# Last experts of the first expert layer in another order, attention's weights under other waits

**Profile.** How to read it: one execution, slowest core, us unless ns; L and a number is a source line. 1 busy time by engine, 2 the same in 40 slices (tenths; PEclk the granted TensorE clock), 3 DMA queues, 4 the chain that set the end, 5 groups by cost and what they waited for, 6 DMA issues and landing times.

```text
span 2205.8 us, 29168 instructions
## 1 busy us (share of the span) xinstructions
PE 1963.3 (89%) x12678; PEld 1026.0 (47%) x12678; DVE 725.9 (33%) x1460; ACT 260.6 (12%) x453; POOL 75.6 (3%) x52
## 2 busy tenths in 40 slices
PE   7999977666667688899999888999999999999998
PEld 5789842222222256477767555334343433333332
DVE  4485543333233356410343474001111122121112
ACT  2241111111111115301000001000000000000000
POOL 0034000000000000000000030000000000000000
PEclk9999988788787789999999998999999999999999
DMA  6201279999999842043433002999999999999997
GB/s 235 110 7 42 91 308 430 431 430 430 430 431 431 341 195 115 31 203 130 186 142 130 0 1 104 432 430 430 431 430 430 431 426 424 431 429 429 426 431 307
DMA packets 51285, 645.12 MB, mean 292 GB/s; under 512 B 8240, under 2 KB 10544, under 8 KB 12368
## 3 DMA queue, kind: packets, MB, share of 16 engines
q1 hardware_dynamic: 51152, 643.17, 69.3%
HBM read 642.10 MB, written 1.05 MB: 292 GB/s over the span
## 4 chain that ended last, share of the span: by engine, by line
PE 78%; DMA 11%; DVE 7%; issue 3%; ACT 2%; SPq 0%; POOLq 0%; POOL 0%; DVEq 0%; ACTq 0%
PE ps L857 75%; DMA slot<-in_moe_w_up 10%; PE ps L1489 1%; DVE xn L2327 1%; PE ps L866 1%; DVE hact L2327 1%; DVE hT L2327 1%; DVE dense_part L3442 1%; PE ps L1606 0%; ACT hact L1925 0%; DVE sg L2327 0%; DVE Rf L2587 0%; DVE xn L2331 0%; ACT hT L1925 0%; DMA x_sb<-in_x 0%
## 5 line engine op out<-in xcount | busy, mean ns | idle before, releaser
L857 PE MATMUL ps<-slot,xgT 128*32 128x512 f32 (+2 forms) x2368 | 398.5, 655 | 64.8 <-issue 39.7
L857 PE MATMUL ps<-hT,slot 128*128 128x256 f32 (+1 forms) x1408 | 312.2, 384 | 2.4 <-DVE hT L2327 2.4
L857 PEld LDWEIGHTS ps<-hT,slot 128*128 128x128 f32 (+1 forms) x1408 | 268.7, 191 | 47.3 <-issue 6.8
L857 PEld LDWEIGHTS ps<-slot,xgT 128*32 128x32 f32 (+2 forms) x2368 | 126.3, 130 | 326.4 <-issue 314.4
L857 PE MATMUL ps<-slot,xgh 128*64 128x512 f32 x1120 | 258.0, 603 | 6.7 <-DMA slot<-in_moe_w_up 6.1
L857 PE MATMUL ps<-slot,hTs 128*64 128x512 f32 (+2 forms) x1232 | 253.5, 596 | 0.6 <-DVE hTs L2917 0.6
L857 PEld LDWEIGHTS ps<-slot,hTs 128*64 128x64 f32 (+2 forms) x1232 | 80.4, 132 | 166.4 <-issue 166.4
L857 PEld LDWEIGHTS ps<-slot,xgh 128*64 128x64 f32 x1120 | 77.2, 138 | 150.7 <-issue 144.2
L857 PE MATMUL ps<-slot,hT 128*128 128x512 f32 (+1 forms) x320 | 140.1, 593 | 3.0 <-ACT hT L1925 3.0
L1925 ACT ACTIVATE sgx<-ps 64x512 f32<-64x512 f32 (+2 forms) x56 | 33.2, 593 | 717.6 <-PE ps L857 717.6
L2327 DVE TENSOR_TENSOR hsb<-ps,sgx 64x512 f32<-64x512 f32 (+2 forms) x56 | 38.8, 694 | 232.3 <-ACT sgx L1925 135.0
(11 more groups left out here) (395 smaller groups left out, 1684.4 us busy)
## 6 DMA issues: line engine op xcount, KB each, us to landing
slot<-in_moe_w_down SPq DMA_DIRECT2D x88, 2048.0 KB, 18.6
slot<-in_moe_w_up SPq DMA_DIRECT2D x88, 2048.0 KB, 17.7
slot<-in_moe_w_gate SPq DMA_DIRECT2D x88, 2048.0 KB, 15.1
slot<-in_dffn_w_gate SPq DMA_DIRECT2D x7, 2048.0 KB, 7.5
slot<-in_dffn_w_up SPq DMA_DIRECT2D x7, 2048.0 KB, 13.0
slot<-in_dffn_w_down SPq DMA_DIRECT2D x7, 2048.0 KB, 7.5
slot<-in_w_in_tiles SPq DMA_DIRECT2D x6, 2048.0 KB, 8.2
slot<-in_att_w_in SPq DMA_DIRECT2D x3, 2048.0 KB, 12.5
```

The lines of the kernel that those rows point to most:

```text
L857: return nc.tensor.matmul(o, l, r, start=start, stop=stop)
```

**Timings so far.**

- time, median of 3 runs: 2207.52 us (2205.67 to 2208.55)
- span of the profiled execution: 2205.8 us
- PE busy: 1963.3 us (89%)
- DVE busy: 725.9 us (33%)
- ACT busy: 260.6 us (12%)
- DMA moved: 645.12 MB, mean 292 GB/s
- chain that ended last: PE 78%, DMA 11%, DVE 7%, issue 3%

**Task.**

```python
N_EXPERTS = 32
TOP_K = 2
D_EXPERT = 512
...
    def expert_block(args):
        xb, e = args
        return (jax.nn.silu(xb @ w_gate[e]) * (xb @ w_up[e])) @ w_down[e]
...
    out = jax.ops.segment_sum(ys * row_w[:, None].astype(ys.dtype), row_tok, num_segments=n_tok)
```

**Patch.** Expert 31's gate and up products are made right behind those of expert 29, ahead of the turning of expert 29's hidden rows. Then follow expert 29's turn and down product, expert 30's gate and up products, expert 31's turn, expert 30's turn, and the two down products, 30 and 31. Expert 31's turned rows get a tile of their own, `hTl`. ScalarE and VectorE follow the same order, and so does the ring. Attention's load `a1` (slot 2) waits for one down product fewer, and `p1` (slot 5) for all of them.

```diff
--- before.py
+++ after.py
@@ -352,6 +352,7 @@
         yq = sb("yq", [P, D], stack=ffn)
         selTq = sb("selTq", [P, T], stack=ffn)
         hTq = sb("hTq", [P, 4, QUART], stack=ffn)
+        hTl = sb("hTl", [P, 4, QUART], stack=ffn)
         slot += [sb(f"slot{i}", [P, KT, FC], stack=ffn) for i in (6, 7)]
         hact_ = hact[:, :, :, :].rearrange("p a b c -> p (a b c)")
         gq, uq = hact_[0:QUART, 0:FC], hact_[0:QUART, FC:2 * FC]
@@ -645,14 +646,21 @@
                 stages = [(("x", 0), 2)]
                 for e in range(N_E1):
                     g, j = e // 4, e % 4
-                    stages.append((("hid", e), 1))
+                    if e < N_E1 - 1:
+                        stages.append((("hid", e), 1))
                     if j == 0 and g:
                         stages.append((("z", g - 1), 4))
                     if j == 1:
                         stages.append((("selT", g), 1))
                     if j == 2 and g + 1 < self.groups:
                         stages.append((("x", g + 1), 2))
-                    stages += [(("hT", e), 1), (("y", e), 1)]
+                    if e == N_E1 - 3:
+                        stages.append((("hid", N_E1 - 1), 1))
+                    if e == N_E1 - 2:
+                        stages.append((("hT", N_E1 - 1), 1))
+                    if e < N_E1 - 1:
+                        stages.append((("hT", e), 1))
+                    stages.append((("y", e), 1))
                 stages.append((("z", self.groups - 1), 4))
                 self.ring = Ring(psum, self.filled, self.emptied, stages)
 
@@ -788,10 +796,10 @@
 
             load("a3", a["att_w_latent"], gu_read, N_E1)
             load("a0", a["att_w_in_2"][0])
-            load("a1", a["att_w_in_2"][1], down_read, N_E1)
+            load("a1", a["att_w_in_2"][1], down_read, N_E1 - 1)
             load("a2", a["att_w_in_2"][2])
             load("p0", a["att_w_out_2"][0])
-            load("p1", a["att_w_out_2"][1])
+            load("p1", a["att_w_out_2"][1], down_read, N_E1)
             sp.wait_ge(mixed, 3)
             sp.dma_start(wq_up[:], a["att_w_q_up_2"][0].rearrange("(t p) n -> p t n", p=P)).then_inc(up_in, 16)
             sp.dma_start(wkv_up[:], a["att_w_kv_up_2"][0]).then_inc(up_in, 16)
@@ -1598,9 +1606,9 @@
                                       q == 0, q == KT // 2 - 1)
                     last.then_inc(ring.filled, 1)
 
-                def turn_hidden(e):
-
-                    pe.wait_ge(m.hid_ready, e + 1)
+                def turn_hidden(e, n):
+
+                    pe.wait_ge(m.hid_ready, n)
                     o = ring.claim(pe, ring.at["hT", e])
                     for f in range(4):
                         last = nc.tensor.transpose(o[:, f * QUART:f * QUART + QUART], hq[:, f * P:f * P + P],
@@ -1615,7 +1623,7 @@
                     for q in range(2):
                         for i in range(4):
                             f = q + 2 * (i // 2)
-                            last = mm(o[QUART * i:QUART * i + QUART, :], hTq[:, f, :],
+                            last = mm(o[QUART * i:QUART * i + QUART, :], (hTq if e < N_E1 - 1 else hTl)[:, f, :],
                                       w[:, f, (i % 2) * 512:(i % 2) * 512 + 512], q == 0, q == 1)
                     last.then_inc(ring.filled, 1)
 
@@ -1635,7 +1643,7 @@
                         last = nc.tensor.transpose(o[:, t * P:t * P + P], sel[:, g % 2, t, :], ident)
                     last.then_inc(ring.filled, 1)
 
-                for e in range(N_E1):
+                for e in range(N_E1 - 2):
                     g, j = e // 4, e % 4
                     hidden(e)
                     if j == 0 and g:
@@ -1644,8 +1652,15 @@
                         turn_choice(g)
                     if j == 2 and g + 1 < m.groups:
                         gather_quad(g + 1)
-                    turn_hidden(e)
+                    if e == N_E1 - 3:
+                        hidden(N_E1 - 1)
+                    turn_hidden(e, e + 1)
                     down_proj(e)
+                hidden(N_E1 - 2)
+                turn_hidden(N_E1 - 1, N_E1 - 1)
+                turn_hidden(N_E1 - 2, N_E1)
+                down_proj(N_E1 - 2)
+                down_proj(N_E1 - 1)
                 scatter(m.groups - 1)
 
             def gather_quad(g):
@@ -2095,15 +2110,24 @@
                 f(st[:, 18 + t:19 + t], top[:, t, 1:2], ACT.Exp, bias=st[:, 14 + t:15 + t]).then_inc(logit_exp, 1)
             def quads(x):
                 m, ring = quads1, quads1.ring
-                for e in range(N_E1):
+                def hid(e, n, before):
+
                     b = ring.take(act, ring.at["hid", e])
                     act.sem_inc(gate_read, 1)
                     act.sem_inc(gu_read, 1)
-                    if e:
-                        ring.landed(act, ring.at["hid", e - 1])
+                    if before is not None:
+                        ring.landed(act, ring.at["hid", before])
                     f(part[:, 0, :], b[2 * QUART:CAP, :], ACT.Copy).then_inc(m.hid_copied, 1)
-                    act.wait_ge(m.gate_sum, e + 1)
+                    act.wait_ge(m.gate_sum, n)
                     f(sgx[0:QUART, :], gq[:, :], ACT.Silu).then_inc(m.silu, 1)
+
+                for e in range(N_E1):
+                    if e < N_E1 - 2:
+                        hid(e, e + 1, e - 1 if e else None)
+                    if e == N_E1 - 3:
+                        hid(N_E1 - 1, N_E1 - 1, N_E1 - 3)
+                    if e == N_E1 - 2:
+                        hid(e, N_E1, N_E1 - 1)
                     b = ring.take(act, ring.at["y", e])
                     act.sem_inc(down_read, 1)
                     if e:
@@ -3021,20 +3045,36 @@
                         o = x_sb[:, t, c * 512:c * 512 + 512]
                         tt(o, b[:, :], o, ALU.add).then_inc(ring.emptied, 1)
 
+                def both_halves(e, n):
+
+                    b = ring.take(dve, ring.at["hid", e])
+                    dve.wait_ge(m.hid_copied, n)
+                    if n > 1:
+                        dve.wait_ge(m.hid_ready, n - 1)
+                    halves(gq[:, :], b, 0, 0).then_inc(m.gate_sum, 1)
+                    halves(uq[:, :], b, 0, 1).then_inc(ring.emptied, 1)
+
+                def product(e, n):
+
+                    dve.wait_ge(m.silu, n)
+                    ring.landed(dve, ring.at["hid", e])
+                    tt(hq[:, :], uq[:, :], sgx[0:QUART, :], ALU.mult).then_inc(m.hid_ready, 1)
+
+                def hidden_turned(e):
+
+                    b = ring.take(dve, ring.at["hT", e])
+                    vec.tensor_copy(flat((hTq if e < N_E1 - 1 else hTl)[:, :, :]), b[:, 0:P]).then_inc(ring.emptied, 1)
+
                 places(0)
                 for e in range(N_E1):
                     g, j = e // 4, e % 4
                     if j == 0:
                         weigh(g)
-                    b = ring.take(dve, ring.at["hid", e])
-                    dve.wait_ge(m.hid_copied, e + 1)
-                    halves(gq[:, :], b, 0, 0).then_inc(m.gate_sum, 1)
-                    halves(uq[:, :], b, 0, 1).then_inc(ring.emptied, 1)
-                    if j == 1 and g + 1 < m.groups:
-                        choose_quad(g + 1)
-                    dve.wait_ge(m.silu, e + 1)
-                    ring.landed(dve, ring.at["hid", e])
-                    tt(hq[:, :], uq[:, :], sgx[0:QUART, :], ALU.mult).then_inc(m.hid_ready, 1)
+                    if e < N_E1 - 2:
+                        both_halves(e, e + 1)
+                        if j == 1 and g + 1 < m.groups:
+                            choose_quad(g + 1)
+                        product(e, e + 1)
                     if j == 0 and g:
                         add(g - 1)
                     if j == 1:
@@ -3042,8 +3082,16 @@
                         vec.tensor_copy(selTq[:, :], b[:, 0:T]).then_inc(ring.emptied, 1)
                     if j == 2 and g + 1 < m.groups:
                         places(g + 1)
-                    b = ring.take(dve, ring.at["hT", e])
-                    vec.tensor_copy(flat(hTq[:, :, :]), b[:, 0:P]).then_inc(ring.emptied, 1)
+                    if e == N_E1 - 3:
+                        both_halves(N_E1 - 1, N_E1 - 1)
+                    if e == N_E1 - 2:
+                        both_halves(e, N_E1)
+                        hidden_turned(N_E1 - 1)
+                        product(e, N_E1)
+                    if e < N_E1 - 1:
+                        hidden_turned(e)
+                    if e == N_E1 - 3:
+                        product(N_E1 - 1, N_E1 - 1)
                     b = ring.take(dve, ring.at["y", e])
                     dve.wait_ge(m.y_copied, e + 1)
                     rows_ = slice(QUART * j, QUART * j + QUART)
```

**Outcome.** The kernel now needs 0.61% less time.

The changed kernel took 2195.35 us (median of 4 runs, 2193.42 to 2198.65), the kernel before beside it 2208.03 us (2205.67 to 2211.63): a ratio of 0.9939, interval 0.9926 to 0.9951, so 12.7 us faster. The forecast was 2200.6 us, with a range from 2196.8 to 2203.6.

What follows compares the result with a forecast made beforehand. The first expert layer was taken as bound by the weight stream until expert 30's up weights land, then by the last two experts' serial chain. 8.6 us less 1, 0.3 and a little clock: net about 7, so 2200.6 us (2196.8 to 2203.6).

Steps and rivals of the forecast that it cites:

- The landing sets the start: First expert layer: expert 30's up weights land at 746.5, where its products start; the change can't shrink the time before.
- 8.6 us go from the end of the chain, 0.3 us come back for one more copy: Last two experts: products 4.60 us, second wait 3.14, transpose and copy about 0.9 go; a VectorE copy costs 0.3.
- 1 us given back because expert 29's down product ends late: Before expert 30's products: down product ends near 747.3 instead of 744.5, so they start some 1 us later.
- A little goes to the granted clock: TensorE's clock, place not stated: a small loss taken off the gain, with no size given.
- The gain reaches the end as it stands: Behind the first expert layer: nothing is tied to absolute time, so the net gain of about 7 us should reach the end.
- The rival, earlier attention loads delaying the last down weights: End of first expert layer: lost idle time returns as lower-clock stretches, giving 2209 us; no chance of its own given.

**Why the prediction was wrong.**

The direction and the main cause were right. The first expert layer's last three experts stood in a serial chain that begins when the up weights of expert 30 land; moving expert 31's gate and up products ahead of that landing takes them out of the chain, and one of two waits for hidden rows with them. That is the main cause of the measured gain: from the landing to the scatter it was 10.4 us less on average, the order alone gave a ratio of 0.9944 against 0.9942 for the whole change, measured side by side, and the two load waits alone gave 0.9999. But the forecast had about 7 us where 12.7 were measured (ratio 0.9939; once more 0.9942), and 2195.35 us lies under its range.

- **The landing sets the start: right.** The up weights landed at 746.5 before and at 746.3 after, and expert 30's products started at 746.57 and 746.38.
- **8.6 us go from the end of the chain, 0.3 us come back for one more copy: right, and 0.9 us too small.** In two executions in which expert 30's products start at the same time and take 5.34 us, one in the old order with 32 idle-time matmuls added, one in the new order, the scatter came 27.3 and 18.1 us behind their start. Of the 9.2 us, 8.5 are the stretch from expert 31's products to its down product; the rest is that down product itself, 2.66 instead of 3.61 us because more of it ran at full clock, less 0.2 us because the rows of expert 30 are turned that much later, behind one more copy.
- **1 us given back because expert 29's down product ends late: this step failed.** It was sized with expert 31's products ending near 741 and the down product at 747.3, 2.8 us later than before and past the landing at 746.5. The products ran at full clock, 3.64 us, and ended at 740.2; the down product started 2.1 us later than before (742.97 against 740.84) and ended near 746.4, with the landing at 746.3. The delay just fitted into the 2 us in which TensorE had waited for the weights anyway, so it cost nothing.
- **"A little goes to the granted clock": this step failed, and with its sign.** Before, TensorE idled 2.09 us ahead of expert 30's products, and these took 5.34 us at a granted clock of 0.68. In the new order the late down product closes that gap to 0 to 1 us in three executions of four, and they take 3.64 us at a clock of 1.00: 1.7 us gained in each. The fourth had a gap of 2.30 us and took 5.34 us. That is 1.3 us on average, and with the 9.2 us above it makes the measured 10.4 us, but for 0.1 us: over the four the stretch from the landing to the scatter is 16.5 us, against 26.9 us in three executions of the old order. Work put into the earlier wait alone doesn't do it: 32 extra matmuls there left a gap of 4.24 us, the 5.34 us, and the time of before (ratio 1.0005, interval 0.9995 to 1.0014).

  So the lower level goes with the gap ahead of these products in all seven traces that have them by themselves, but that the gap causes it is not shown. The length of an idle time doesn't settle the level elsewhere: expert 29's down product stood behind 2.36 or 2.37 us in all four executions of the change's order, and took 3.27 to 3.54 us in three and 1.92 us in the fourth, which is the one where expert 30's products were slow. One can read this as a slow stretch that falls either on the down product, where it costs nothing as long as it ends by the landing, or on the products behind the landing. By the Trainium skill, "TensorE: Matmul & The Clock Gate", section "What's actually happening", the throttled level is the default and activity releases it; these traces agree in so far as 5.34 us stand behind every gap from 2.09 us up and 3.64 us behind gaps up to 0.97 us, while the down product shows that both levels come behind one and the same gap.
- **The gain reaches the end as it stands: too small by 1.5 us.** From the scatter to the output's store the old order took 1425.9 to 1426.3 us in three traces and a new one 1424.2 to 1424.8 us in five, though the work there is the same. 0.8 us of it lie late in attention, where two groups of eight products took 1.55 and 1.52 us at the lower level before and 0.87 and 0.85 us after, behind the same wait of 2.2 us, and 0.4 us in attention's first products; 0.3 us lie further on. Why a slow stretch drops out there was not tried, so its cause stays open; it was missing in every trace of a new order.
- **The rival, earlier attention loads delaying the last down weights: didn't happen.** Expert 31's down weights took 9.4 us from issue to landing in the changed kernel and 11.7 us before, though attention's first load now comes while they are on their way. But they are close to the path now: their slot is freed by the late down product of expert 29, so they were issued at 746.6, 2.0 us later than before, and landed at 756.0, where the weight load of their product starts at 757.0. In the repeated runs of the change and of the order alone that weight load did wait for the landing, though TensorE showed no idle time between the two down products. The loads' waits changed in the old order (2208.27 us against 2207.95) don't bear on this rival, since attention's loads came there only when those weights had landed.

The sum is then 10.4 + 1.5 = 11.9 us. What is left, 0.8 us to the 12.7 measured first and 2.2 us to the 14.1 measured the second time, was not traced to anything. It is no more than what executions differ by: the landing itself lay anywhere from 744.9 to 748.6 us in the eight traces, ahead of all that the change touches, and in the three of the old order it happened to be 1.2 us later on average than in the four of the new one. The expectation for the repeated run, 10 to 11.5 us, was too low as well: it took the chain's share from single traces.

**What to carry to other kernels.**

Look for work whose inputs have long been there and which stands behind a late landing, and put it into the waits ahead of it; what it delays there is free as long as it still ends by the landing. In which of the two idle times ahead of the landing the work stands mattered little: with expert 31's products behind expert 29's down product instead of ahead of its turn, the scatter came 17.7 us after the landing in the one trace, against 15.6 to 18.2 us, 16.5 on average, for the order as changed. Look also at what the delayed work holds up in its turn: here the last down weights were issued 2.0 us later than before, and in two traces of four the first weight load of their product waited for them, so what is taken from this chain next will meet them. When such a move is sized, price the work behind the landing at both of TensorE's levels, since the level can change with the gap: here 5.34 us behind a gap of over 2 us and 3.64 us behind one of 1 us or none.

**What the runs showed of the hardware that had not been expected.**

- Expert 30's products, 32 matmuls of 128x512, took 5.34 us behind 2.09 to 4.24 us of idle time, in four executions of the eight, and 3.64 us behind 0 to 0.97 us, in three (the eighth has 64 in 7.06 us, without idle time). Behind 32 more matmuls some microseconds earlier the down product next to them took 1.92 instead of 3.64 us, but these took 5.34 us all the same.
- The granted clock can differ far behind a change, where nothing is changed: a stretch of attention, 69 to 159 us behind the start of the last scatter, had a clock of 0.98 in place of 0.96 and was 0.8 us shorter.
- Executions of one kernel differ by up to 9 us here (2193.25 to 2202.36), so a median of four told the change and the order alone apart by 3.8 us where 9 and 10 executions leave 0.9 us.
